# First modulations in eight strips of rows, share transfers three turns later as single steps, weights split behind the opening rope pair

## The chip, the cores and the metric

One core of a Trainium2 chip (trn2). The metric is the device time of one execution in microseconds (us), as the median of several runs. Five engines work beside each other: TensorE (PE in the profile; PEld is its weight loads), VectorE (DVE), ScalarE (ACT), GpSimd (POOL) and SyncE (SP), which here issues nearly all DMAs. Each walks its own list of instructions in order, and semaphores tie them together.

## The reference, cut to what matters

x is 1024 tokens by 1024 features, fp32. Two blocks follow each other, the first of two layers (a short convolution, then dilated attention), the second of latent attention with a top-k choice and of a gated feed-forward. The change touches the start of the first layer and the heads of the second.

```python
def adaln_pre_norm(x, c, g, w_mod, b_mod):
    mod = jax.nn.silu(c) @ w_mod + b_mod
    shift, scale, gate = jnp.split(mod, 3, axis=-1)
    h = rms_norm(x, g, NORM_EPS) * (1.0 + scale[:, None, :]) + shift[:, None, :]
    return h, gate
...
def dilated_mixer(h, w_in, w_out, cos, sin):
...
    q, k, v, z = jnp.split(h @ w_in, [G * E, 2 * G * E, 2 * G * E + E], axis=-1)
    q = apply_rope(q.reshape(B, S, G, H, Dh), cos, sin)
    k = apply_rope(k.reshape(B, S, G, H, Dh), cos, sin)
...
    for g in range(G):
        r = DIL_RATES[g]
...
        o, lse = banded_attention(to_strided(q[:, :, g], r)[:, :, :, None],
                                  to_strided(k[:, :, g], r), to_strided(v, r), half)
...
    wts = jax.nn.softmax(jnp.stack(lses, axis=0), axis=0)
    o = jnp.sum(wts[..., None] * jnp.stack(outs, axis=0), axis=0)
    y = o.reshape(B, S, E).astype(h.dtype) * jax.nn.silu(z)
    return y @ w_out
```

So the first layer can't start its projection before shift and scale are there (2048 of the 3072 columns of a 1024 by 3072 matrix, 8.39 MB). In the second layer each of 8 heads attends three times (rates 1, 4 and 16), and the three results are weighted by a softmax over their log-denominators, the *shares*: 3 numbers for each head and token.

## The kernel before, in words

A class `Plan` writes one list of steps for the whole program, and every engine's function (`tensor`, `vector`, `scalar`, `gpsimd`, `sync`) walks the same list and emits its part of each step, with waits on what earlier steps have signalled. The order of the steps is thus the order of each engine's instructions. A step may have parts on several engines.

*Products.* A product is fp32 by splitting: h and w are each a high part and the rest, and three matmuls make one (h_hi with w_hi, h_lo with w_hi, h_hi with w_lo, L1154). A weight item is a block of 1024 rows by 128 columns (512 KB). `load_next` puts its DMA on SP's queue into one of 3 buffers w_raw (L2229, `RAW`); `hand_on` adds its split: w_hi on ScalarE (L1809), w_lo on GpSimd (L2122), into one of 2 places (`SPLIT`). Items that are modulations (w_mod, ada_w) are not split; their column sums are made from w_raw by VectorE, GpSimd or TensorE, between the products. `take_block` takes the next item for a product, and `look_ahead` hands items on until one behind the taken is split, though never past the second behind the last taken. `product` (L403) has two token halves of 24 matmuls each; in the middle and at the end of each half it calls `next_waiting`, which in the dilated layer is one *turn* of a calendar. A turn is so 12 matmuls of a product, and what the calendar adds between them. `product_pair` (L414) makes the two opening items of a stage together; for the rope pair each of its four role steps (one per item and half) also counts a turn.

*The opening.* `setup` (L523) loads the parameters, the first two of 16 column blocks `w_own` of w_mod, x in 8 pieces of 128 rows by 4 KB, then the other 14 blocks, all on SP's queue. A block is 1024 rows of 512 bytes. The blocks are shared out by turn (`line`): three of five to TensorE (8 matmuls of one column, L1171), one to VectorE (multiply by silu(c) and add in halves, L1452 to L1459), one to GpSimd (L2130 to L2137), whose results TensorE still adds up over the partitions (L1179). Between them stand the transpositions of x (`turn_x`, L1194, copied out by ScalarE, L1816), the squares (ScalarE L1826) with their sums (VectorE L1476), the sum over features (`token_sums`, TensorE L1203), root and reciprocal, its spread over the partitions (VectorE L1503, TensorE L1210), the gain (VectorE L1464), and then the norm: `norm_wide` (VectorE L1512), h_hi (ScalarE) and h_lo (VectorE L1518, GpSimd L2153), from which the first product reads.

*The heads.* `dilated` (L580) fills the calendar with 32 turns for each head (`TURNS`). While TensorE makes the products of the next head (rope q and k, with the swap of halves on ScalarE L1896 and L1897, and the multiplications and the sum on VectorE L1585, L1591, L1596), the calendar adds for head `hd`, at base b = 32 hd:
- scores with their exponentials at b+10 to b+28, v transposed (`v_turn`, TensorE L1288) at b+28 on;
- `stat_turn` at b+30: the row maxima and sums are turned (TensorE L1230), copied out (ScalarE L1922) and parked in DRAM by SP;
- `stat_gather` at b+31: SP fetches them in seven pieces (L2253, L2256, L2259) into `sheet`, ordered by token;
- `mix` at b+33: the softmax over three rates on 8 partitions (VectorE L1628 to L1643, exponential on ScalarE L1927), and, in the same step, SP parks the shares in DRAM (L2266) once `mix` is done;
- `share_gather` at b+35: SP fetches them (L2272 to L2278);
- `share_turn` at b+36: ScalarE sorts the sheet (L1935), TensorE turns it (L1241), VectorE copies it out (L1651);
- `scale` (VectorE L1660), `p_turn` (TensorE L1249) and `values` (L1271) from b+37, b+38 and b+40 on, `gate` (L1667) at b+51.

The last head's late steps stand beside the first products of the layer's second weight (`out`). SP's queue is in order: a park that waits for `mix` holds up the weight loads that stand behind it.

## Time and profile before

| | |
|---|---|
| median of 3 runs | 3253.71 us (3251.84 to 3255.67) |
| the profiled execution | 3268.65 us, of which the span is 3266.9 |
| mean granted TensorE clock | 0.934 |
| busy: TensorE matmul, weight load | 2916.2 us (89%), 2340.4 us (72%) |
| busy: VectorE, ScalarE, GpSimd | 1510.6 (46%), 1071.6 (33%), 996.3 us (30%) |
| DMA | 185.29 MB, mean 57 GB/s over the span |
| opening, up to the first product | 0 to 93.3 us |

The span is the time from the first to the last instruction that the profiler saw; the execution's own time is that and what lies around it. Busy times are sums over an engine's instructions, and overlap between engines. A clock of 1.00 is TensorE at full speed; a share below it says how far the chip throttled it. The times of all views count from the span's start.

### The profile page before, as it was taken

The numbers are of one execution on the slowest core, as the hardware profiler recorded it, in microseconds if no ns is written. First come the engines' busy times: TensorE is split into PE (matmuls) and PEld (weight loads), VectorE is DVE, ScalarE is ACT, GpSimd is POOL, SyncE is SP. The second block draws the span as 40 slices with busy tenths as digits, with TensorE's granted clock in tenths as the row PEclk, the third lists the DMA queues.
The fourth block names the chain that finished last, engine by engine and source line by source line (L and its number), as shares of the span: only waits on it lengthen the run. The fifth ranks groups of instructions, "written<-read, shape, count | busy, mean of one in ns | idle before, by whom it ended". The sixth has DMA issues, their size and how long they took to land.

```text
span 3266.9 us, 34200 instructions
## 1 busy us (share of the span) xinstructions
PE 2916.2 (89%) x13257; PEld 2340.4 (72%) x13257; DVE 1510.6 (46%) x2759; ACT 1071.6 (33%) x2030; POOL 996.3 (30%) x682
## 2 busy tenths in 40 slices
PE   5899999699998899998979879776689999999998
PEld 5777877477787787877867546544477788888886
DVE  3544354445354453453544269799834122212124
ACT  2311112343333433433434336543243212212122
POOL 2322222343343343333322324222032323323231
PEclk8899999899999999999989878889899999999998
DMA  6222322222222122122221211000021111111211
GB/s 189 55 81 68 87 78 71 100 79 62 56 59 60 54 64 55 54 65 54 65 73 28 75 32 41 3 1 1 1 76 34 50 47 51 43 55 39 59 40 64
DMA packets 318267, 185.29 MB, mean 57 GB/s; under 512 B 11870, under 2 KB 313498, under 8 KB 317850
## 3 DMA queue, kind: packets, MB, share of 16 engines
q1 hardware_dynamic: 318106, 183.11, 19.5%
q8 instruction: 105, 1.72, 0.2%
q14 instruction: 56, 0.46, 0.0%
HBM read 169.80 MB, written 13.28 MB: 56 GB/s over the span
## 4 chain that ended last, share of the span: by engine, by line
PE 72%; DVE 14%; DMA 4%; ACT 4%; issue 3%; POOL 2%; SPq 1%; DVEq 0%; ACTq 0%; POOLq 0%
PE psum L1154 59%; DVE work_t L1718 4%; DVE top_t L1716 4%; PE psum L1271 3%; PE psum L1220 2%; DMA w_raw_t<-in_conv_w_in 1%; DMA w_raw_t<-in_dil_w_in 1%; PE psum L1249 1%; POOL w_lo_t L2122 1%; PE psum L1403 1%; PE psum L1347 1%; DVE w_raw_t L1455 1%; PE psum L1210 1%; PE psum L1373 1%; PE psum L1171 1%
## 5 line engine op out<-in xcount | busy, mean ns | idle before, releaser
L1154 PE MATMUL psum<-h_hi_t,w_hi_t 128*128 128x512 f32 x2576 | 1054.3, 409 | 75.3 <-POOL w_lo_t L2122 50.8
L1154 PE MATMUL psum<-h_hi_t,w_lo_t 128*128 128x512 f32 x2576 | 1020.5, 396 | 0.0
L1154 PE MATMUL psum<-h_lo_t,w_hi_t 128*128 128x512 f32 x2576 | 1019.5, 396 | 0.0
L2122 POOL TENSOR_TENSOR w_lo_t<-w_raw_t,w_hi_t 128x1024 fp32r<-128x1024 f32 (+4 forms) x223 | 481.1, 2158 | 1650.6 <-ACT w_hi_t L1809 1650.6
L1154 PEld LDWEIGHTS psum<-h_hi_t,w_hi_t 128*128 128x128 f32 x2576 | 494.6, 192 | 191.8 <-issue 61.8
L1154 PEld LDWEIGHTS psum<-h_hi_t,w_lo_t 128*128 128x128 f32 x2576 | 493.1, 191 | 108.2
L1154 PEld LDWEIGHTS psum<-h_lo_t,w_hi_t 128*128 128x128 f32 x2576 | 495.2, 192 | 98.9 <-issue 0.8
L1809 ACT ACTIVATE w_hi_t<-w_raw_t 128x1024 fp32r<-128x1024 f32 (+4 forms) x223 | 211.4, 948 | 528.5 <-DMA w_raw_t<-in_conv_w_in 248.2
L1537 DVE SCALAR_TENSOR_TENSOR x_t<-psum,mod_t,x_t 128x512 f32<-128x512 f32 x128 | 95.9, 750 | 305.6 <-PE psum L1154 305.5
L1585 DVE TENSOR_TENSOR rot_t<-psum,cos_t 128x512 f32<-128x512 f32 x96 | 66.3, 690 | 245.2 <-PE psum L1154 225.5
L1716 DVE MAX8 top_t<-work_t 128x8 f32<-128x384 f32 (+5 forms) x192 | 171.3, 892 | 5.0
L1718 DVE MATCH_REPLACE8 work_t<-top_t,work_t 128x384 f32<-128x384 f32 (+5 forms) x192 | 168.1, 875 | 0.0
L1915 ACT ACTIVATE prob_t<-prob_t,stat_t 128x256 f32<-128x256 f32 (+2 forms) x192 | 88.2, 460 | 239.3 <-DVE stat_t L1620 239.3
L1154 PE MATMUL psum<-f_hi_t,w_hi_t 128*128 128x512 f32 x352 | 136.9, 389 | 0.0
L1154 PE MATMUL psum<-f_lo_t,w_hi_t 128*128 128x512 f32 x352 | 136.9, 389 | 0.0
L1154 PE MATMUL psum<-f_hi_t,w_lo_t 128*128 128x512 f32 x352 | 136.9, 389 | 0.0
L1383 PE MATMUL psum<-x_t,q_t 128*128 128x512 f32 (+3 forms) x192 | 91.5, 594 | 46.2 <-DVE w_stat_t L1746 41.6
L1896 ACT ACTIVATE swp_t<-psum 64x512 f32<-64x512 f32 x96 | 57.1, 594 | 212.7 <-DVE rot_t L1585 212.2
L1776 DVE TENSOR_SCALAR f_cv_t<-u_pad_t,par_b_t 128x1024 f32<-128x1024 f32 x22 | 16.6, 754 | 233.2 <-ACT u_pad_t L2096 233.2
L2175 POOL TENSOR_TENSOR work_t<-work_t,relu_t 128x512 f32<-128x512 f32 (+1 forms) x70 | 75.0, 1088 | 158.6 <-ACT relu_t L2048 158.6
L1403 PEld LDWEIGHTS psum<-v_tok_l_t,w_prob_t_t 128*128 128x128 f32 x576 | 81.2, 216 | 49.5 <-ACT w_prob_t_t L2062 32.3
L1591 DVE TENSOR_TENSOR swp_t<-swp_t,sin_t 128x512 f32<-128x512 f32 x96 | 72.3, 753 | 94.8 <-ACT swp_t L1897 94.0
(230 smaller groups left out, 4019.9 us busy)
## 6 DMA issues: line engine op xcount, KB each, us to landing
w_raw_t<-in_dil_w_in SPq DMA_DIRECT2D x64, 512.0 KB, 4.4
w_raw_t<-in_ada_w SPq DMA_DIRECT2D x48, 512.0 KB, 5.6
w_raw_t<-in_f_w_in SPq DMA_DIRECT2D x44, 512.0 KB, 3.8
w_raw_t<-in_conv_w_in SPq DMA_DIRECT2D x32, 512.0 KB, 4.5
w_raw_t<-in_w_mod SPq DMA_DIRECT2D x32, 512.0 KB, 5.7
w_own_t<-in_w_mod SPq DMA_DIRECT2D x16, 512.0 KB, 7.5
x_park<-x_t SPq DMA_DIRECT2D x2, 4096.0 KB, 13.5
x_t<-x_park SPq DMA_DIRECT2D x16, 512.0 KB, 5.9
```

The costliest lines, as they stand in the source:

```text
L1154: done = e.matmul(bank_of(room), wp[:, s, k, :], ap[:, k, half_of(h)], start=(k == 0 and i == 0), stop=(k == kt - 1 and i == 2))
L1271: done = e.matmul(to, v_tok[g][0:n, ch, :], prob_t[0:n, j % 2, s, q0:q0 + n_q], start=(s == 0 and j in (0, 2)), stop=(j == BUNDLES - 1 and ...
L1383: done = e.matmul(bank_of(room)[:, a0:z0], q_all[:, hd, i * P:(i + 1) * P], k_all[:, hd, a0:z0], start=True, stop=True)
L1403: done = e.matmul(blocks_of(room)[:, s % 4, :], w_prob_t[:, s % 2, j, :], v_tok_l[:, j, hd * P:(hd + 1) * P], start=(j == 0), stop=(j == i))
L1537: e.scalar_tensor_tensor(out=x[:, d, half_of(h)], in0=bank_of(room), scalar=mod[:, gate_col:gate_col + 1], in1=x[:, d, half_of(h)], op0=AL ...
L1591: e.tensor_tensor(sines, sines, sin[:, half_of(h)], ALU.mult).then_inc(*up("rope_sin", gi, j, h))
L1716: e.max(top8[:, :], scores).then_inc(*up("top8", i, r))
L1718: e.match_replace(scores, top8[:, :], scores, TAKEN).then_inc(*up("taken", i, r))
L1809: e.activation(w_hi[:, s, 0:kt, :], w_raw[:, n % RAW, 0:kt, :], ACT.Copy).then_inc(*up("w_hi", n))
L1915: e.activation(row, row, ACT.Exp, bias=stat[:, hd % 2, 2, c:c + 1], scale=D_SCALE, accum_out=stat[:, hd % 2, 1, c:c + 1]).then_inc(*up("p_ ...
L2122: e.tensor_tensor(w_lo[:, s, 0:kt, :], w_raw[:, n % RAW, 0:kt, :], w_hi[:, s, 0:kt, :].bitcast(F32), ALU.subtract).then_inc(*up("w_lo", n))
L2175: e.tensor_tensor(o, o, relu[:, u, 0:z0 - a0], ALU.add).then_inc(*up("score_sum", i, hh, u))
```

## The change

Three places of the plan and what they need on the engines.

1. *Opening.* The 16 column blocks become 8 strips of 128 rows by 2048 columns (8 KB in a row, 1.05 MB each), loaded by the new step `load_mod`; with two weight loads ahead of the strips 6 and 7. ScalarE issues the loads of x. VectorE multiplies each strip by its silu(c) and adds it to one sum of 128 by 2048 (`mod_rows`); one step `mod_first` adds that over the partitions with 16 matmuls of one column and adds the bias. ScalarE squares x by rows of tokens and sums in the same instruction (`square_rows`), so `token_sums` is gone here, and root, reciprocal and spread come before the last two strips. The splits of the first two weights are handed on there too.
2. *Heads.* Everything behind `stat_turn` gets later turns, and the two parks become steps of their own on SP (`stat_park`, `share_park`): stat_turn 30, stat_park 31, stat_gather 32, mix 34, share_park 36, share_gather 37, share_turn 39, scale from 40, p_turn from 41, values from 43, gate 54.
3. *Opening pair.* In `product_pair` the places of both weights count as free at once behind the products, and for the rope pair `look_ahead` is called there, ahead of the rope steps.

```diff
@@ product_pair
+        for n in blocks:
+            self.slot_free[self.slot[n]] = ("product", n, 1)
+        if roles[0][0] == "rope":
+            self.look_ahead()
         for n, (role, key) in zip(blocks, roles):
-            self.slot_free[self.slot[n]] = ("product", n, 1)
             for h in range(NH):
@@ setup
+        for k in range(KD):
+            self.add("load_mod", k)
+            if k == KD - 3:
+                self.load_next()
+                self.load_next()
         while self.load_next():
             pass
...
-        for j in range(2 * KD):
-            line = ("pe", "v", "pe", "g", "pe")[j % 5]
-            if line == "pe":
-                self.add("mod_pe", j, self.take(self.all_banks, "mod", j))
-            else:
-                self.modulation(line, j, 0, ("own", j))
...
-        self.finish_sum()
+        for i in range(NT):
+            for u in range(2):
+                self.add("turn_x", i, u, self.take(self.all_banks, "x_in", i, u))
+            self.add("square_rows", i)
+        for k in range(KD - 2):
+            self.add("mod_rows", k)
+        for h in range(NH):
+            self.add("root", "x", 0, h, D)
+        self.x_rooms = [self.spread("x", 0, h, ("xn", "x", h, KD - 1)) for h in range(NH)]
+        self.hand_on()
+        self.hand_on()
+        for k in range(KD - 2, KD):
+            self.add("mod_rows", k)
+        self.add("mod_first", self.take(self.all_banks, "mod", 2 * KD - 1))
         self.add("gain", 0, KD, "norm_g", 0)
@@ conv
-        self.hand_on()
-        self.hand_on()
-        self.modulated_norm("x", 0, 0)
+        for h in range(NH):
+            self.norm_half("x", h, 0, 0, 0, self.x_rooms[h])
@@ dilated
-                at(b + 37 + j, self.add, "scale", hd, j)
-                at(b + 38 + j, p_turn, hd, j)
-                at(b + 40 + j, values, hd, j)
+                at(b + 40 + j, self.add, "scale", hd, j)
+                at(b + 41 + j, p_turn, hd, j)
+                at(b + 43 + j, values, hd, j)
...
-            at(b + 31, self.add, "stat_gather", hd)
-            at(b + 33, self.add, "mix", hd)
-            at(b + 35, self.add, "share_gather", hd)
-            at(b + 36, lambda: self.add("share_turn", hd, self.take(st_banks, "share", hd)))
-            at(b + 51, lambda: self.add("gate", hd, o_room[hd]))
+            at(b + 31, self.add, "stat_park", hd)
+            at(b + 32, self.add, "stat_gather", hd)
+            at(b + 34, self.add, "mix", hd)
+            at(b + 36, self.add, "share_park", hd)
+            at(b + 37, self.add, "share_gather", hd)
+            at(b + 39, lambda: self.add("share_turn", hd, self.take(st_banks, "share", hd)))
+            at(b + 54, lambda: self.add("gate", hd, o_room[hd]))
@@ tensor
-                elif kind == "mod_pe":
...
+                elif kind == "mod_first":
...
+                    for c in range(2 * KD):
+                        done = e.matmul(bank_of(room)[:, c:c + 1], first_acc[:, c * P:(c + 1) * P], ones[:, 0:1], start=True, stop=True)
@@ vector
+                elif kind == "mod_rows":
...
+                        e.scalar_tensor_tensor(out=first_acc, in0=w_first[:, k, :], scalar=silu_c[:, k:k + 1], in1=first_acc,
+                                               op0=ALU.mult, op1=ALU.add).then_inc(*up("mod_rows", k))
@@ scalar
+                if kind == "begin":
+                    for i in range(NT):
+                        e.dma_start(x_rows[:, i, :], ins["x"][0, i * P:(i + 1) * P, :]).then_inc(*landed("x%d" % i, "in"))
...
+                elif kind == "square_rows":
...
+                    e.activation(spare, x_rows[:, i, :], ACT.Square, accum_out=factor[:, 1, i:i + 1]).then_inc(*up("square_rows", i))
@@ sync
-                    for j in range(2):
-                        e.dma_start(w_own[j][:, :, :], block_of(ins["w_mod"][0], j)).then_inc(*landed("own%d" % j, j))
-                    for i in range(NT):
-                        e.dma_start(x_rows[:, i, :], ins["x"][0, i * P:(i + 1) * P, :]).then_inc(*landed("x%d" % i, "in"))
-                    for j in range(2, 2 * KD):
-                        e.dma_start(w_own[j][:, :, :], block_of(ins["w_mod"][0], j)).then_inc(*landed("own%d" % j, j))
+                elif kind == "load_mod":
+                    k, = a
+                    e.dma_start(w_first[:, k, :], ins["w_mod"][0, k * P:(k + 1) * P, 0:2 * D]).then_inc(*landed("first%d" % k))
...
-                elif kind == "stat_turn":
-                    hd, _ = a
+                elif kind == "stat_park":
+                    hd, = a
...
-                elif kind == "mix":
+                elif kind == "share_park":
```

The first place where the order moves is VectorE's in the opening, from its last modulation block of before to the norm (`w_own` are the blocks, `mod_acc` a partial sum, `par_a` parameters, `mod` the finished modulations, `factor` the reciprocal roots). Before:

```order
L1452 TENSOR_TENSOR w_own_t<-w_own_t,silu_c_t 128x1024
L1455 TENSOR_TENSOR w_own_t<-w_own_t 128x512
L1455 TENSOR_TENSOR w_own_t<-w_own_t 128x256
L1459 TENSOR_TENSOR mod_acc_t<-w_own_t 128x128
L1441 TENSOR_TENSOR mod_t<-psum,par_a_t 128x1
L1437 TENSOR_TENSOR mod_t<-psum,par_a_t 128x1
L1441 TENSOR_TENSOR mod_t<-psum,par_a_t 128x1
L1437 TENSOR_TENSOR mod_t<-psum,par_a_t 128x1 x2
L1441 TENSOR_TENSOR mod_t<-psum,par_a_t 128x1
L1464 SCALAR_TENSOR_TENSOR gain_t<-mod_t,par_a_t 128x8
L1482 RECIPROCAL factor_t<-factor_t 128x4 x2
L1503 TENSOR_TENSOR norm_wide_t<-ident_t,factor_t 128x512 x2
```

After (`w_first` are the strips, `norm_acc` the sum that they share):

```order
L1449 TENSOR_SCALAR norm_acc_t<-w_first_t,silu_c_t 128x2048
L1452 SCALAR_TENSOR_TENSOR norm_acc_t<-w_first_t,silu_c_t,norm_acc_t 128x2048 x5
L1503 RECIPROCAL factor_t<-factor_t 128x4 x2
L1524 TENSOR_TENSOR norm_wide_t<-ident_t,factor_t 128x512 x2
L1452 SCALAR_TENSOR_TENSOR norm_acc_t<-w_first_t,silu_c_t,norm_acc_t 128x2048 x2
L1458 TENSOR_TENSOR mod_t<-psum,par_a_t 128x16
L1485 SCALAR_TENSOR_TENSOR gain_t<-mod_t,par_a_t 128x8
L1533 SCALAR_TENSOR_TENSOR norm_wide_t<-x_t,gain_t,psum 128x512 x2
```

All modulations come out in one addition over 16 columns, and the reciprocals and their spread have moved ahead of the last two strips.

The second place is SP's queue from the last piece of a head's statistics on, through its shares. Before:

```order
L2259 DMA sheet_t<-stat_park 8x2x128
L2266 DMA share_park<-sheet_t 8x384
L2272 DMA sheet_t<-share_park 8x8x16
L2275 DMA sheet_t<-share_park 4x2x64 x2
L2278 DMA sheet_t<-share_park 8x128
L2229 DMA w_raw_t<-in_dil_w_in 128x8x128
L2229 DMA w_raw_t<-in_ada_w 128x8x128
```

After:

```order
L2289 DMA sheet_t<-stat_park 8x2x128
L2259 DMA w_raw_t<-in_dil_w_in 128x8x128
L2259 DMA w_raw_t<-in_ada_w 128x8x128
L2296 DMA share_park<-sheet_t 8x384
L2302 DMA sheet_t<-share_park 8x8x16
L2305 DMA sheet_t<-share_park 4x2x64 x2
L2308 DMA sheet_t<-share_park 8x128
```

The two weight loads, which stood behind the five transfers of the shares, stand ahead of them.

The third place is ScalarE behind the opening rope pair, around the next weight's split (three more pairs of swaps stand ahead of these rows in both kernels). Before:

```order
L1896 ACTIVATE swp_t<-psum 64x512
L1897 ACTIVATE swp_t<-psum 64x512
L1809 ACTIVATE w_hi_t<-w_raw_t 128x1024 x2
L1896 ACTIVATE swp_t<-psum 64x512
L1897 ACTIVATE swp_t<-psum 64x512
L1915 ACT_TABLE_LOAD
```

After:

```order
L1929 ACTIVATE swp_t<-psum 64x512
L1930 ACTIVATE swp_t<-psum 64x512
L1832 ACTIVATE w_hi_t<-w_raw_t 128x1024 x2
L1929 ACTIVATE swp_t<-psum 64x512
L1930 ACTIVATE swp_t<-psum 64x512
L1948 ACT_TABLE_LOAD
```

Only the line numbers differ: the split stands where it stood.

## Rows read from the trace of the kernel before

**Rows 1.** TensorE's waits, whole span: who waited for whom, us in total, times, longest.
```profile
PE psum L1241 <- ACT sheet_t L1935: 61.3, 8, 8.5
...
PE psum L1154 <- POOL w_lo_t L2122: 50.8, 17, 25.1
...
PE psum L1179 <- DVE mod_acc_t L1459: 29.6, 5, 8.4
```

**Rows 2.** Table by stretch: from:to, length, busy us of each engine, clock, DMA share, GB/s.
```profile
21.00:42.00 21.00, 17.26 (x83) 17.26 (x84) 0.63 (x4) 4.18 (x7) 8.23 (x7) 1.00 1.17 285
...
883.60:889.60 6.00, 5.97 (x17) 4.98 (x18) 0.18 (x1) 0.00 (x0) 5.77 (x5) 0.50 0.00 0
```

**Rows 3.** Timeline of the opening: start, us, engine, line, operation, [idle before].
```profile
0.74 0.39 SPq L2209 DMA_DIRECT2D ident_t<-in_identity  x1
...
71.41 3.29 DVE L1452 TENSOR_TENSOR w_own_t<-w_own_t,silu_c_t 128x1024 f32<-128x1024 f32 x1
...
84.03 3.55 PE L1203 MATMUL psum<-ones_t,norm_acc_t 128*128 128x1 f32 x16
...
90.90 1.41 DVE L1512 SCALAR_TENSOR_TENSOR norm_wide_t<-x_t,gain_t,psum 128x512 f32<-128x512 f32 x2 [1.63 <-PE psum L1210]
...
93.33 0.77 PE L1154 MATMUL psum<-h_hi_t,w_hi_t 128*128 128x512 f32 x1 [0.77 <-DVE h_lo_t L1518]
```

**Rows 4.** DMA view of 9 to 21 us, in 40 equal slices.
```profile
GB/s 343 346 307 282 299 319 297 328 328 341 396 396 396 382 410 396 410 396 410 437 410 437 437 410 437 410 410 410 410 423 396 423 437 423 410 410 423 382 423 411
...
DMA packets 2237, 4.66 MB, mean 389 GB/s; under 512 B 141, under 2 KB 1235, under 8 KB 2237
```

**Rows 5.** Timeline of VectorE in the feed-forward.
```profile
2529.15 2.60 DVE L1779 SCALAR_TENSOR_TENSOR f_cv_t<-u_pad_t,par_b_t,f_cv_t 128x1024 f32<-128x1024 f32 x2
```

**Rows 6.** Groups by line and shape, 0 to 94 us: busy us, mean ns.
```profile
L1816 ACT ACTIVATE x_t<-psum 128x512 f32<-128x512 f32 x16 | 9.2, 595 | 41.2 <-PE psum L1194 41.2
...
L2122 POOL TENSOR_TENSOR w_lo_t<-w_raw_t,w_hi_t 128x1024 fp32r<-128x1024 f32 x2 | 5.6, 2804 | 1.5 <-ACT w_hi_t L1809 1.5
```

**Rows 7.** Timeline of SP's queue, head 1.
```profile
863.86 0.46 SPq L2259 DMA_DIRECT2D sheet_t<-stat_park  x1
...
873.78 0.28 SPq L2266 DMA_DIRECT2D share_park<-sheet_t  x1
...
876.80 0.46 SPq L2278 DMA_DIRECT2D sheet_t<-share_park  x1
...
877.30 0.40 SPq L2229 DMA_DIRECT2D w_raw_t<-in_dil_w_in  x1
```

**Rows 8.** Timelines of VectorE, GpSimd and ScalarE, head 1.
```profile
867.31 0.82 DVE L1628 TENSOR_TENSOR sheet_t<-sheet_t 8x256 f32<-8x256 f32 x1
...
868.80 0.47 POOL L2137 TENSOR_TENSOR mod_acc_t<-w_raw_t 128x128 f32<-128x128 f32 x1
...
881.90 1.06 ACT L1809 ACTIVATE w_hi_t<-w_raw_t 128x1024 fp32r<-128x1024 f32 x1 [4.85 <-DMA w_raw_t<-in_dil_w_in]
```

**Rows 9.** Timeline of TensorE, heads 1 and 7.
```profile
869.58 0.60 PE L1288 MATMUL psum<-ident_t,v_t_t 128*128 128x128 f32 x4
...
883.63 1.44 PE L1241 MATMUL psum<-ident_t,sheet_t 24*128 24x24 f32 x6 [7.96 <-ACT sheet_t L1935]
...
1660.43 1.44 PE L1241 MATMUL psum<-ident_t,sheet_t 24*128 24x24 f32 x6 [5.44 <-ACT sheet_t L1935]
```

**Rows 10.** The chain that ended last: one product at full clock.
```profile
172.59 11.03 PE psum L1154 x48
```

**Rows 11.** The statistics' transfers, from issue to landing.
```profile
DMA to landing us min/median/max: 1.8/1.8/2.7
```

**Rows 12.** Timeline of VectorE, head 1, dense turns.
```profile
916.40 4.37 DVE L1660 TENSOR_SCALAR prob_t<-prob_t,share_t 128x256 f32<-128x256 f32 x2
```

**Rows 13.** Timelines of ScalarE and TensorE at the opening rope pair.
```profile
640.77 1.06 ACT L1809 ACTIVATE w_hi_t<-w_raw_t 128x1024 fp32r<-128x1024 f32 x1
...
644.54 0.76 PE L1154 MATMUL psum<-h_hi_t,w_hi_t 128*128 128x512 f32 x1 [25.06 <-POOL w_lo_t L2122]
```

68 lines of the change are left out of this document (37 added, 31 removed).

## The prediction

> **What bounds the kernel now.** The page's first part has TensorE busy for most of the span, so a change pays where TensorE stands still, or where it runs at half its clock. The view of TensorE's waits names the places [rows 1]: 61.3 us ahead of the share turn (L1241), in 8 waits, one for each head; 50.8 us ahead of products for a split weight, half of it in a single wait of 25.1 us; and in the opening 29.6 us for VectorE's modulation parts. The table by stretch [rows 2] shows that after a share wait the granted clock is 0.50 for 6 us (1.2 instead of 2.4 GHz). The opening lasts 93.3 us, to the first product. The rest of the kernel (conv, latent attention, feed-forward) the change leaves alone.
>
> **Part 1, the opening.** Now its order is a zigzag between engines, though its weights had arrived long before. The first product starts at 93.33 [rows 3]. The change replaces 16 column blocks by eight strips of 128 rows and 8 KB per partition, which VectorE adds into one sum as they land, and moves x to ACT's queue. Three chains must end.
> - *Transfers.* x is 4.19 MB and the strips are 8.39 MB; two weight blocks (1.05 MB) go ahead of strips 6 and 7. While x's rows of 4 KB flowed, 389 GB/s moved on average and 437 in the best slices [rows 4], and 285 while blocks with rows of 512 bytes did [rows 2]. No row has 8 KB; I take 389, the nearest, with 285 and 437 as bounds. 12.58 / 389 is 32.3 us, 1.05 / 285 is 3.7 us. SP's first issue stands at 0.74 us [rows 3]; with ACT issuing x then, I let the flow start at 2.5. The last strip is there at 38.5 (at 285 throughout: 50).
> - *VectorE.* A multiply-add over 1024 columns takes 1.30 [rows 5] (two in 2.60). Over 2048 it is this minus its fixed part of about 0.2, doubled, plus 0.2: 2.35 us. A strip comes about every 2.7 us, so only the last is exposed: 38.5 + 2.35 is 40.9. GpSimd splits the two blocks meanwhile at 2.80 us each [rows 6], and beside such a split a VectorE multiply of 1024 columns took 3.29 us [rows 3]; up to 2 us more, of which I take 0.4: 41.3.
> - *ScalarE* has 16 copies of 0.595 [rows 6] and eight squares over 1024 columns, about 1.1 each by its 0.595 for 512: some 19 us from 9 on, so it is done near 29 and hidden by the transfers; its eight issues of x end before the parameters are turned. If the transfers were twice as fast it would be the bound.
>
> Then 16 matmuls of one column, 3.55 by 16 of the same form [rows 3], the bias and gain, two small operations (0.4), and from the first norm operation to the first product 2.43 (90.90 to 93.33 [rows 3]): 41.3 + 3.55 + 0.4 + 2.43 is 47.7, with about 0.2 for hand-overs 47.9. **The term is 93.3 - 47.9 = -45.4 us**, between -34 (285 GB/s throughout) and -49 (437 GB/s, no contention). The two splits are over by then, at about 37. What follows, the norm of both halves and the first pair, is unchanged.
>
> The Trainium skill (DMA: Bandwidth & Descriptors, Where 436 GB/s comes from) says that the HBM side, about 358 GB/s, binds a transfer between HBM and SBUF. The row of 389 is above that, so the trace doesn't agree. By the rule the long rows would take 35.1 us, and the total would be 2.8 us higher.
>
> **Part 2, the share transfers.** SP's queue is the cause, not the transfers alone. The statistics have been fetched by 864.3; then SP stands at the park of the shares, which waits for VectorE's mix, until 873.78, and only behind the share transfers issue the two weight loads, at 877.30 [rows 7]. The first was free to go when GpSimd's sum of a modulation ended, at 869.27 [rows 8]. ScalarE has the split of that weight ahead of the share sort, and so waits until 881.90 [rows 8]; TensorE arrives at 875.67 (883.63 - 7.96) and turns the shares at 883.63 [rows 9]. The change sets the loads ahead of the share park, and the share turn three turns later.
> - TensorE's pace: from 869.58 (turn 34) to 875.67 (turn 36) it is 3.05 us a turn with a transposition in the first [rows 9]; turns 36 to 39 have only products, 12 matmuls each at the 0.23 of 48 in 11.03 [rows 10], so 2.76. It arrives at 875.67 + 8.3 = 883.9.
> - The shares: the mix starts after a rope sum that now stands ahead of it, some 2.6 us of swap and sum later than 867.31 [rows 8], at 869.9. Its length to the park was 6.47; so the park issues at 876.4 at the latest. From park to the issue of the last fetch it was 3.02 (873.78 to 876.80 [rows 7]), landing takes 1.8 for such small transfers [rows 11], the sort of two small copies 0.6: 881.8. The shares are ready 2.1 us ahead of TensorE. The wait goes.
> - Behind the park SP now holds the fetches and the loads of turn 40, which wait for a GpSimd sum of about 886 in any case. The weight load issues at 869.3, lands at 873.7, is split by 880.5, and is needed at about 887.
>
> For seven heads the waits are 61.3 less the last head's 5.44 [rows 9]: 55.9 us. Behind each, 6 us at half the clock [rows 2] hold 3 us of work: 7 x 3.0 is 21 us that come back because the clock stays up. In the last head the turns are short, 1.4 us each, since they hold 6 matmuls. TensorE arrives 4.1 later, the shares about 2 later: a wait of 3 to 4 us stays, with products that came behind it now ahead. I take -2.5. 55.9 + 21 + 2.5: **the term is -79 us**, between -84 and, if every head kept a wait of 3 us and with it the slow clock, -37.
>
> The p turns, values and the gate come three turns later too. They run beside the next head's scores for nine turns instead of six. Now such turns have VectorE at up to 4.37 us for one pair of scalings when GpSimd works beside it [rows 12], and TensorE still waits for nothing there. I cost it at nothing; its cover is the one turn between scaling and transposition.
>
> **Part 3, weights behind the opening rope pair.** TensorE stands 25.06 us because ScalarE splits the next weight only after four rope swaps, at 640.77 [rows 13]. The new call looks as if it moved that split forward. It doesn't: the look-ahead hands on blocks up to two behind the last taken, and those two are modulations, which aren't split. The third, the rope weight, is handed on by the modulation that follows, behind the swaps, as before; the order printed for ScalarE is the same in both kernels. SP's loads there are the same too. **The term is 0.**
>
> **The sum.** -45.4 - 79 + 0 is -124.4 us. The profiled execution took 3268.65 us (span 3266.9), so 3144.3. The median of the three runs is 15 us below that, 3253.71; the same difference gives **3129 us**.
>
> **Rivals.**
> - *Half hidden.* The mix is held up on VectorE, or the sort on ScalarE, by more than the 2.1 us of slack, and TensorE still waits at the share turn. [...] Against: GpSimd's work ends at 869.3, before the new mix. With 3 us left in seven heads, 7 x 6.0 is 42: 3171 us. Chance 0.14.
> - *The opening is later.* The strips' multiply-adds beside the splits, or slower strips, cost 4 to 8 us: 3135. For it the 3.29; against it, the splits end before the last strip. Chance 0.12. The Trainium skill (GPSIMD Engine Reference, Specifications) has GpSimd's SBUF interfaces shared with VectorE, in contention when a VectorE operation has two SBUF inputs, as the strips' have; the 3.29 agrees. By it the two strips that meet a split would be stretched as well, 2 us on the total.
> - *Part 3 works after all*, through a weight wait that I misread: up to the 25.1 us less the 8 that the rope sums need, -16.5: 3113. Against it stands the printed order. Chance 0.04.
> - *Slower than before.* In the nine dense turns VectorE has, per turn, a pair of scalings (1.2), half of a score bundle and half of the rope work, some 2.8 us of TensorE's 3.1. Should contention raise that above 3.1, TensorE waits for VectorE in each turn. To eat 124 us and 6.5 more over seven heads of nine turns, a turn would have to grow by 2.1 us, beyond 5.2. 3260 us or more. One 4.37 shows that it can happen once, not in nine turns running. Chance 0.02.
>
> The forecast itself gets 0.62; 0.06 is left for smaller mixtures between it and the first rival.
>
> **Range and chances.** Below: 4 us of a faster opening and a few more of clock, to 3116; part 3 lies just outside. Above: the late opening, and the half-hidden shares with up to 2 us a head, to 3160. A measurement of this kernel can tell about 0.2%, 6.5 us, from no change. Every case but the last is faster by more: faster 0.97, same 0.01, slower 0.02.
>
> **What would show it.** The first product at 44 to 51 us; VectorE's eight strip operations at 1.3 and 2.3 to 2.5, the last ending 2 to 4 us after the last strip. No wait at the share turn in heads 0 to 6, 3 to 4 us in head 7, and a clock of 1.00 where 0.50 stood. The wait behind the rope pair unchanged at about 25 us. It is wrong if the share turn still waits on ScalarE's sheet, if a new wait of TensorE for VectorE's scaled rows takes its place, or if the first product is later than 55.

## The result and the profile after

| | before | after |
|---|---|---|
| median | 3253.68 us (3251.84 to 3255.67, 4 runs) | 3164.07 us (3163.66 to 3165.13, 4 runs) |
| ratio | | 0.9726, 95% interval 0.9714 to 0.9738 |
| profiled execution's span | 3266.9 us | 3162.4 us |
| mean granted clock | 0.934 | 0.948 |

The change makes the kernel 89.6 us faster. The forecast was 124.4 us (3129, range 3116 to 3160), so the time lies 4 us above the range. The direction was right, and the likeliest case was not: what came is mostly the first rival, "half hidden".

In the view of TensorE's waits of the changed kernel (who waited for whom, us in total, times, longest) the share turn has moved to L1252 and the split's wait to L1166; the rows of before are [rows 1].

```profile
PE psum L1166 <- POOL w_lo_t L2155: 45.0, 16, 23.3
...
PE psum L1252 <- ACT sheet_t L1968: 20.5, 8, 2.8
...
PE psum L1260 <- DVE prob_t L1680: 1.4, 2, 0.8
```

The share wait has fallen from 61.3 to 20.5 us, and not to about 3. In seven heads it is 2.79 us each, in the last 0.99. The last head's wait was forecast at 3 to 4 us and is smaller, too. The wait for VectorE's scaled rows (L1260) is small: the later, denser turns cost next to nothing, as forecast.

The timeline of the opening (start, us, engine, line, operation; in brackets the idle time before) shows the last two strips, GpSimd's two splits, the sum over the partitions and the first product [rows 3]:

```profile
36.57 2.35 DVE L1452 SCALAR_TENSOR_TENSOR norm_acc_t<-w_first_t,silu_c_t,norm_acc_t 128x2048 f32<-128x2048 f32 x1 [2.07 <-DMA w_first_t<-in_w_mod]
39.15 4.12 DVE L1452 SCALAR_TENSOR_TENSOR norm_acc_t<-w_first_t,silu_c_t,norm_acc_t 128x2048 f32<-128x2048 f32 x1 [0.23 <-DMA w_first_t<-in_w_mod]
...
43.42 6.96 PE L1182 MATMUL psum<-ones_t,norm_acc_t 128*128 128x1 f32 x32 [5.74 <-DVE norm_acc_t L1452]
53.33 0.77 PE L1166 MATMUL psum<-h_hi_t,w_hi_t 128*128 128x512 f32 x1 [2.95 <-DVE h_lo_t L1539]
...
L2155 POOL TENSOR_TENSOR w_lo_t<-w_raw_t,w_hi_t x2: 2570/3508/4446, 34.1 to 36.7; 128x1024 fp32r<-128x1024 f32 x2
```

The last row is the view of one tile, min/median/max in ns. The first product starts at 53.33 in place of 93.33. The last strip was there at about 39.1 (38.5 forecast), so the choice of the rate was good: the view of the DMAs has a mean of 377 GB/s from 6 to 42 us. But its multiply-add took 4.12 us, where the one before took 2.35, and the sum over the partitions 6.96 us, where 3.55 was forecast. ScalarE's squares ended at 31.3, where 29 was forecast, and stayed hidden.

For the heads, the timelines of SP, VectorE, ScalarE and TensorE around the share turn of head 1 [rows 7 to 9]:

```profile
814.23 0.40 SPq L2259 DMA_DIRECT2D w_raw_t<-in_dil_w_in  x1
...
820.10 0.30 SPq L2296 DMA_DIRECT2D share_park<-sheet_t  x1
...
823.18 0.46 SPq L2308 DMA_DIRECT2D sheet_t<-share_park  x1
...
828.53 0.68 DVE L1605 TENSOR_TENSOR rot_t<-psum,cos_t 128x512 f32<-128x512 f32 x1
...
829.24 0.59 ACT L1929 ACTIVATE swp_t<-psum 64x512 f32<-64x512 f32 x1 [3.91 <-DVE rot_t L1605]
829.86 0.59 ACT L1930 ACTIVATE swp_t<-psum 64x512 f32<-64x512 f32 x1
830.47 0.64 ACT L1968 ACTIVATE sheet_t<-sheet_t 24x128 f32<-24x128 f32 x2
...
831.25 0.81 PE L1252 MATMUL psum<-ident_t,sheet_t 24*128 24x24 f32 x6 [2.79 <-ACT sheet_t L1968]
```

The chain that the prediction was about ends in time. The weight load issues at 814.23, ahead of the park, and is no longer held up. The last fetch of the shares issues at 823.18; with the 1.8 us of [rows 11] it has landed before 825.5. TensorE arrives at 828.46 (831.25 less 2.79), some 3 us after the shares have landed. With the sort's 0.6 that leaves 2.4 us of slack, near the 2.1 forecast. Yet it waits. The sort stands in ScalarE's queue behind the two rope swaps of the half product that has just ended, and these wait for VectorE's multiplication (828.53), which waits for that same product's end. So 0.69 + 0.59 + 0.59 + 0.64 us and the hand-overs lie between TensorE's arrival and its share turn. Behind it the table by stretch (length, busy us of PE, PEld, DVE, ACT, POOL, clock, DMA share, GB/s) still has TensorE at half its clock, but for some 3 us instead of 6 [rows 2]:

```profile
832.80:835.80 3.00, 3.00 (x8) 2.34 (x7) 1.34 (x4) 0.41 (x1) 0.00 (x0) 0.50 1.05 289
```

And the wait behind the opening rope pair [rows 13] stands as forecast, 23.35 us in place of 25.06:

```profile
596.03 0.77 PE L1166 MATMUL psum<-h_hi_t,w_hi_t 128*128 128x512 f32 x1 [23.35 <-POOL w_lo_t L2155]
```

### The profile page after: what moved, and what is told of

Its sections match the earlier page's. It is cut to its first block, busy times and chain, and to the rows that moved or that the text cites. A ratio compares the mean times of both kernels' runs of the same rounds, so it can differ in the third digit from the quotient of the medians.

```text
span 3162.4 us, 33803 instructions
## 1 busy us (share of the span) xinstructions
PE 2860.6 (90%) x13101; PEld 2287.1 (72%) x13101; DVE 1509.3 (48%) x2726; ACT 1072.4 (34%) x2030; POOL 990.1 (31%) x670
## 4 chain that ended last, share of the span: by engine, by line
PE 75%; DVE 13%; issue 3%; ACT 3%; DMA 2%; POOL 2%; SPq 1%; DVEq 0%; ACTq 0%; POOLq 0%
PE psum L1166 62%; DVE work_t L1738 4%; DVE top_t L1736 4%; PE psum L1282 3%; PE psum L1231 2%; PE psum L1260 1%; DMA w_raw_t<-in_conv_w_in 1%; POOL w_lo_t L2155 1%; PE psum L1414 1%; PE psum L1358 1%; PE psum L1299 1%; DVE w_raw_t L1476 1%; PE psum L1221 1%; PE psum L1384 1%; DVE w_raw_t L1473 1%
## 5 line engine op out<-in xcount | busy, mean ns | idle before, releaser
L1166 PE MATMUL psum<-h_hi_t,w_hi_t 128*128 128x512 f32 x2576 | 1047.7, 407 | 74.1 <-POOL w_lo_t L2155 45.0
L1166 PE MATMUL psum<-h_hi_t,w_lo_t 128*128 128x512 f32 x2576 | 1016.7, 395 | 0.0
L1166 PE MATMUL psum<-h_lo_t,w_hi_t 128*128 128x512 f32 x2576 | 1015.8, 394 | 0.0
L1166 PEld LDWEIGHTS psum<-h_hi_t,w_hi_t 128*128 128x128 f32 x2576 | 491.9, 191 | 189.6 <-issue 53.5
L1166 PEld LDWEIGHTS psum<-h_hi_t,w_lo_t 128*128 128x128 f32 x2576 | 490.9, 191 | 107.2
L1166 PEld LDWEIGHTS psum<-h_lo_t,w_hi_t 128*128 128x128 f32 x2576 | 492.1, 191 | 98.0 <-issue 0.5
L1166 PE MATMUL psum<-f_hi_t,w_hi_t 128*128 128x512 f32 x352 | 136.9, 389 | 0.0
L1166 PE MATMUL psum<-f_lo_t,w_hi_t 128*128 128x512 f32 x352 | 136.9, 389 | 0.0
L1166 PE MATMUL psum<-f_hi_t,w_lo_t 128*128 128x512 f32 x352 | 136.9, 389 | 0.0
L1394 PE MATMUL psum<-x_t,q_t 128*128 128x512 f32 (+3 forms) x192 | 94.6, 612 | 45.8 <-DVE w_stat_t L1766 41.1
L1611 DVE TENSOR_TENSOR swp_t<-swp_t,sin_t 128x512 f32<-128x512 f32 x96 | 69.4, 723 | 101.6 <-ACT swp_t L1930 101.0
L1616 DVE TENSOR_TENSOR qk_t<-rot_t,swp_t 128x512 f32<-128x512 f32 x96 | 113.2, 1179 | 3.3
```

The lines of the kernel that those rows point to most:

```text
L1166: done = e.matmul(bank_of(room), wp[:, s, k, :], ap[:, k, half_of(h)], start=(k == 0 and i == 0), stop=(k == kt - 1 and i == 2))
L1394: done = e.matmul(bank_of(room)[:, a0:z0], q_all[:, hd, i * P:(i + 1) * P], k_all[:, hd, a0:z0], start=True, stop=True)
L1616: e.tensor_tensor(to, cosines.rearrange("p (i c) -> p i c", c=r), sines.rearrange("p (i c) -> p i c", c=r), ALU.add).then_inc(*up("qk", gi ...
```

## The experiments

The ratios are to the kernel before, run beside each on the same chip; its median was 3253.7, 3254.1, 3261.6 and 3252.9 us in the four comparisons, so times of different comparisons are set side by side through the ratios (1 per mille is 3.25 us). An interval of 0.0015 either way is 5 us: differences of that size between two comparisons can't be told from none.

**The sort ahead of the swaps (sort_ahead).** A step of its own on ScalarE, one turn earlier:

```diff
+            at(b + 38, self.add, "share_sort", hd)
             at(b + 39, lambda: self.add("share_turn", hd, self.take(st_banks, "share", hd)))
...
-                elif kind == "share_turn":
-                    hd, room = a
+                elif kind == "share_sort":
+                    hd, = a
```

> The changed kernel still waits at the share turn, 2.79 us in each of heads 0 to 6. Theory Q (place in ScalarE's queue): the shares have landed some 5 us before; the sort stands behind the two swaps of the rope half that has just ended, and these wait for VectorE's multiplication (0.69 + 1.21 + 0.64 and hand-overs = 2.8 us). Here the sort is a step of its own one turn earlier, ahead of those swaps. Q expects no wait at the share turn, full clock behind it, and a time lower by 7 x (2.8 + 1.4) = 29 us: 3135 us (3128 to 3142). Rival L (the shares land too late, SP's and the DMA's chain is too slow): the wait stays at 2.8 us or more and the time at 3164.

Measured: 0.9665 (0.9651 to 0.9679), median 3144.53 us. Theory Q holds, and L falls: the share wait is gone in heads 0 to 6, and the clock behind it is 1.00. These are its timeline at head 1, its table by stretch behind it, and its view of waits:

```profile
823.93 0.84 PE L1253 MATMUL psum<-ident_t,sheet_t 24*128 24x24 f32 x6
```

```profile
824.50:830.50 6.00, 6.00 (x29) 4.90 (x29) 2.44 (x6) 1.19 (x2) 2.37 (x3) 1.00 0.33 92
```

```profile
PE psum L1261 <- DVE prob_t L1681: 10.0, 7, 1.9
```

The gain is 20 us, not the 29 that Q priced. The last row is as large as the difference: a wait of 10.0 us in sum that was 1.4 in the changed kernel. TensorE, some 3 us earlier in each head, gets to the rows that it turns before VectorE has scaled them. Why this costs more here than in turn_38, which has 3.9 us of the same wait at nearly the same pace, no run tells.

**The share turn at 38 (turn_38).** One number, 39 to 38; all else is kept.

> Share turn, with its sort, one turn earlier (38), in the middle of a half, so that no swap of a half just ended stands right ahead of the sort; the turns of all other steps are kept. TensorE arrives some 2.8 us earlier. Q expects a wait of 0.3 to 1.2 us (landing at about 425 in a turn, sort 0.64 us, TensorE there within the same microsecond) and 3135 to 3150 us. Rival L expects the wait to grow by the 2.8 us by which TensorE arrives earlier, to 5.6 us, and 3180 us.

("425 in a turn" should read 825.5 us in head 1.) Measured: 0.9663 (0.9647 to 0.9680), median 3141.99 us. Q again: the wait is 0.41 us in heads 0 to 6 where L wanted 5.6, and the clock behind it stays at 1.00. The shares were on time for even the earlier turn. The sort still stands behind two swaps there (818.00 and 0.59 us, then the sort at 818.62), but they belong to a half product that ended a turn earlier, so the sort has already begun when TensorE arrives (819.01).

```profile
819.41 0.81 PE L1252 MATMUL psum<-ident_t,sheet_t 24*128 24x24 f32 x6 [0.40 <-ACT sheet_t L1968]
```

```profile
819.40:825.40 6.00, 5.99 (x29) 5.09 (x30) 3.44 (x5) 1.19 (x2) 4.72 (x4) 1.00 0.00 0
```

The wait of the last head, where no swaps stand ahead of the sort and the turns are short, grew from 0.99 to 2.68 us. Behind it the clock is 0.50 for 6 us:

```profile
1543.25:1549.25 6.00, 6.00 (x17) 4.98 (x18) 4.41 (x18) 0.00 (x0) 0.00 (x0) 0.50 1.02 411
```

**SP's order undone, the three turns kept (park_in_mix).**

```diff
             at(b + 34, self.add, "mix", hd)
-            at(b + 36, self.add, "share_park", hd)
-            at(b + 37, self.add, "share_gather", hd)
+            at(b + 34, self.add, "share_park", hd)
+            at(b + 34, self.add, "share_gather", hd)
```

> The three later turns are kept; on SP the park and the four fetches of the shares stand again ahead of the two weight loads, as before the change. My account: the first load issues at about 823.7 in head 1 in place of 814.2, lands at 828.1, and ScalarE, which has the split of that weight ahead of the swaps and the sort, waits for it; the share wait becomes 4 to 5 us in place of 2.8, and the time 3164 + 7 x 2.2 = 3179 us (3172 to 3190). Rival: the three turns do it all and SP's order is worth nothing: 3164 us, wait 2.8 us.

Measured: 0.9869 (0.9849 to 0.9889), median 3211.13 us. Both expectations were wrong about the size: without SP's new order the three later turns bring nothing that the time shows. The share wait is 8.3 to 9.0 us in heads 0 to 6 and 61.8 in sum (before: 61.3), and the time is that of the new opening alone (next). Only the last head is better off, with 0.98 us where the kernel before waits 5.44: there the three later turns are enough. The timelines of SP, ScalarE, VectorE and TensorE at head 1:

```profile
826.19 0.41 SPq L2259 DMA_DIRECT2D w_raw_t<-in_dil_w_in  x1
...
830.34 1.06 ACT L1832 ACTIVATE w_hi_t<-w_raw_t 128x1024 fp32r<-128x1024 f32 x1 [5.73 <-DMA w_raw_t<-in_dil_w_in]
...
832.66 1.70 DVE L1611 TENSOR_TENSOR swp_t<-swp_t,sin_t 128x512 f32<-128x512 f32 x1 [6.00 <-ACT swp_t L1930]
834.40 2.27 DVE L1616 TENSOR_TENSOR qk_t<-rot_t,swp_t 128x512 f32<-128x512 f32 x1
836.59 0.68 DVE L1605 TENSOR_TENSOR rot_t<-psum,cos_t 128x512 f32<-128x512 f32 x1
...
838.53 0.64 ACT L1968 ACTIVATE sheet_t<-sheet_t 24x128 f32<-24x128 f32 x2
...
839.32 1.44 PE L1252 MATMUL psum<-ident_t,sheet_t 24*128 24x24 f32 x6 [8.28 <-ACT sheet_t L1968]
```

The load of the weight issues at 826.19, its split waits 5.73 us, and behind the split stand the swaps of the half before; VectorE's multiplication (L1611) and sum (L1616) of that half, stretched to 1.70 and 2.27 us, hold up the next multiplication to 836.59, and only then come the last swaps and the sort. The expectation had counted ScalarE's queue and left out VectorE's steps between two swaps: some 4 us.

**The opening alone (opening_alone).** The new opening, with the heads' calendar and SP's order of before.

```diff
-                at(b + 40 + j, self.add, "scale", hd, j)
-                at(b + 41 + j, p_turn, hd, j)
-                at(b + 43 + j, values, hd, j)
+                at(b + 37 + j, self.add, "scale", hd, j)
+                at(b + 38 + j, p_turn, hd, j)
+                at(b + 40 + j, values, hd, j)
...
+            at(b + 30, self.add, "stat_park", hd)
+            at(b + 31, self.add, "stat_gather", hd)
+            at(b + 33, self.add, "mix", hd)
+            at(b + 33, self.add, "share_park", hd)
+            at(b + 35, self.add, "share_gather", hd)
+            at(b + 36, lambda: self.add("share_turn", hd, self.take(st_banks, "share", hd)))
+            at(b + 51, lambda: self.add("gate", hd, o_room[hd]))
```

> New opening, turns and SP order of the heads as before the change. If the gain of the opening is what the traces show (first product at 53.3 in place of 93.3), the time is 3253.7 - 40 = 3214 us (3210 to 3218), with 8 waits of 5.4 to 8.5 us at the share turn. If the two parts interact (part of the opening's gain given back in the conv stage, or heads that gain from something else), it differs from 3214 by more than 4 us.

Measured: 0.9865 (0.9850 to 0.9879), median 3209.84 us. So the opening is worth 44 us, and the heads the rest: (0.9865 - 0.9726) x 3253.7 = 45 us. The 4 us by which 44 is more than the first product shows lie inside the interval, which is 5 us either way.

**The kernel before, profiled again (before_again).**

> The kernel before, unchanged, profiled a second time. The first profile lies 15 us above the median of its runs. If that was chance, this profile has a span near 3252, the conv stage (first product to the end of the long wait behind the rope pair) takes some 543 us in place of 551, and the share waits are 61 us in sum again. If the profile of this kernel is always long, the span is 3264 to 3268 and the conv stage 551 again, and the new opening itself shortens that stage.

Measured: 3260.04 us, on the chip whose median is 3261.6. Neither case fits whole. This profile isn't long against its chip, and the share waits are 61.4 us again. The stage between the first product and the end of the opening rope pair took 523.2 us (90.2 to 613.4), and in the first profile 526.2 (93.3 to 619.5). In eight profiles with the new opening (two of the changed kernel, sort_ahead, turn_38, park_in_mix, opening_alone, opening_late_split and opening_scale_first) it took 515.5 to 520.2. So the first profile was some 3 us longer there than the second, and the stage seems to be 3 to 8 us shorter behind the new opening; two profiles of the kernel before are few for this, and why it should be so no run here tells.

**The split really put ahead (split_ahead).** Part 3 as its words say it: items are handed on until one that is split is among them.

```diff
         if roles[0][0] == "rope":
-            self.look_ahead()
+            while not any(self.items[m].split for m in range(blocks[-1] + 1, self.n_split)):
+                self.hand_on()
+            while self.load_next():
+                pass
```

> The changed kernel, but behind the opening rope pair items are handed on until one that is split is among them, ahead of the rope steps. My account of part 3: the change's call handed on only the two modulations, so TensorE still waits 23.35 us, to 596.0. Now ScalarE has this split ahead of the first swap, can start it when the pair's products end at about 572 and GpSimd is done near 576. Expected: the long wait falls from 23.4 to 3 to 8 us and the time by 12 to 20 us, to 3148 us (3143 to 3153). Rival: the rope sums, which start only when the tables are there at 580.3 and last to 593.7, or the PSUM banks that they hold, set the end, and the wait comes back under another name: 3160 to 3164 us.

Measured: 0.9677 (0.9661 to 0.9693), median 3153.76 us; against the changed kernel's 0.9726 that is 16 us, in the middle of what was expected (the two ratios come from different comparisons, with 4 and 5 us either way). The wait of 23.35 is gone, and TensorE works without a pause until it wants the first scores, whose sums the rope still owes. TensorE's and VectorE's timelines:

```profile
596.19 1.83 PE L1234 MATMUL psum<-qk_t 128*128 128x192 f32 x4 [13.93 <-DVE qk_t L1619]
...
582.78 0.69 DVE L1608 TENSOR_TENSOR rot_t<-psum,cos_t 128x512 f32<-128x512 f32 x1 [18.34 <-DMA pair_m_t<-in_pair_mask]
```

The rival was half right: a part of the wait comes back under another name, behind the last of the rope's tables (18.34 us on VectorE). In the changed kernel VectorE waits for that table as well (17.31 us), and in the kernel before (19.04 us): the swaps that held up the split there were late because of it.

**The second split late (opening_late_split).**

```diff
+                    if n == 1:
+                        q.wait_ge(*at("mod_rows", KD - 1))
                     q.wait_ge(*at("w_hi", n))
```

> The changed kernel, but GpSimd's split of the second weight waits for the last strip's multiply-add. Theory C (contention): VectorE's last multiply-add took 4.12 us in place of 2.35 because GpSimd's split ran beside it. Expected: 2.35 us, GpSimd's two splits 2.5 to 2.8 us each in place of 2.57 and 4.45, and the first product at 51.6 in place of 53.3. Rival: the last multiply-add is slow for another reason (the strip's last rows were still landing): it stays near 4.1 us and the first product at 53.3. 1.7 us is too little to be seen in the time.

Measured: 3166.54 us (one run, in which 1.7 us can't be seen). Theory C holds in the trace: timelines of VectorE, GpSimd and TensorE.

```profile
38.40 2.35 DVE L1452 SCALAR_TENSOR_TENSOR norm_acc_t<-w_first_t,silu_c_t,norm_acc_t 128x2048 f32<-128x2048 f32 x1 [0.24 <-DMA w_first_t<-in_w_mod]
...
33.42 2.57 POOL L2157 TENSOR_TENSOR w_lo_t<-w_raw_t,w_hi_t 128x1024 fp32r<-128x1024 f32 x1 [32.98 <-ACT w_hi_t L1832]
40.83 2.35 POOL L2157 TENSOR_TENSOR w_lo_t<-w_raw_t,w_hi_t 128x1024 fp32r<-128x1024 f32 x1 [4.84 <-DVE norm_acc_t L1452]
...
40.90 6.96 PE L1182 MATMUL psum<-ones_t,norm_acc_t 128*128 128x1 f32 x32 [4.02 <-DVE norm_acc_t L1452]
50.80 0.77 PE L1166 MATMUL psum<-h_hi_t,w_hi_t 128*128 128x512 f32 x1 [2.95 <-DVE h_lo_t L1539]
```

Beside VectorE's last two strips the second split took 4.45 us and the last strip 4.12; apart from each other they take 2.35 each. The first product comes 2.5 us earlier, of which 0.75 is a last strip that landed earlier.

**Scale first (opening_scale_first).** The last strip in two halves, the sum over the partitions in two times 16 passes:

```diff
-        self.add("mod_first", self.take(self.all_banks, "mod", 2 * KD - 1))
+        self.add("mod_first", 1, self.take(self.all_banks, "mod_scale"))
         self.add("gain", 0, KD, "norm_g", 0)
+        self.add("mod_first", 0, self.take(self.all_banks, "mod", 2 * KD - 1))
...
+                        for part in ((slice(D, 2 * D), slice(0, D)) if k == KD - 1 else (slice(0, 2 * D),)):
+                            done = ("mod_half",) if k == KD - 1 and part.start else ("mod_rows", k)
+                            e.scalar_tensor_tensor(out=first_acc[:, part], in0=w_first[:, k, part], scalar=silu_c[:, k:k + 1],
+                                                   in1=first_acc[:, part], op0=ALU.mult, op1=ALU.add).then_inc(*up(*done))
```

> Late split as in opening_late_split, and the last strip in two halves of 1024 columns, scale first: TensorE adds the scale half over the partitions while VectorE makes the shift half, and VectorE adds the bias of each half apart. If the 32 passes of 0.22 us (6.96 us in all, where 3.55 was forecast) are TensorE's own time and start 1.05 us earlier, the first product comes at 53.3 - 1.75 - 1.05 = 50.5, and the time is lower by 2.8 us: 3161 us, inside what a comparison can tell. If the passes are bound by something else, it stays at 51.6 or later.

Measured: 0.9712 (0.9698 to 0.9727), median 3165.63 us; the changed kernel's 0.9726 lies inside the interval. The trace shows the step:

```profile
39.85 6.96 PE L1183 MATMUL psum<-ones_t,norm_acc_t 128*128 128x1 f32 x32 [2.61 <-DVE norm_acc_t L1455]
49.40 0.77 PE L1167 MATMUL psum<-h_hi_t,w_hi_t 128*128 128x512 f32 x1 [2.59 <-DVE h_lo_t L1547]
```

The passes start 1.05 us earlier than in opening_late_split and last as long, so it isn't VectorE that paces them, and the first product comes at 49.40.

**Together.** Four kernels side by side: the changed kernel, the three gains in one, the same with the last head's share turn back at 39, and last with the tables loaded ahead of x's parking.

> The changed kernel, unchanged, on the chip of the three runs beside it, since chips differ (the median of the kernel before was 3253.7, 3254.1 and 3261.6 in the three comparisons so far). Expected: a ratio of 0.9726 to the kernel before, within 0.0015, and in the trace 8 share waits with 20.5 us in sum and the long wait of 23.3 us.

> turn_38, split_ahead and opening_scale_first in one kernel. If the three gains lie in different stretches they add up: 21 + 16 + 4 = 41 us below the changed kernel, ratio 0.960 (0.958 to 0.963), 3123 us where the kernel before takes 3253.7. If they pay for each other (the earlier split brings the heads into another phase, or the share wait comes back), the ratio is 0.965 or more. In the last head the share wait is 2.7 us with half the clock behind it, as in turn_38.

> As all_three, but the share turn of the last head, where no swaps stand in ScalarE's queue and the turns are short, stays at 39. Expected: its wait 1.0 us in place of 2.7 and no slow clock behind it, 1.7 + 1 us: ratio lower by 0.0008, which the trace shows and the times hardly do.

```diff
-            at(b + 39, lambda: self.add("share_turn", hd, self.take(st_banks, "share", hd)))
+            at(b + (39 if hd == HEADS - 1 else 38), lambda: self.add("share_turn", hd, self.take(st_banks, "share", hd)))
```

> As all_three_last_39, and SP issues the tables of the rope (cos, sin, the masks) ahead of the 4.19 MB of x that it parks in DRAM. In split_ahead TensorE waited 13.9 us at the first scores for the rope's sums, and VectorE 18.3 us for the last table (in place at 582.8). If the tables are what holds the rope up, they are there some 9 us earlier, VectorE starts when the first product of the pair ends, and the wait at the first scores falls from 13.9 to 4 to 6 us: 9 us less than all_three_last_39, ratio 0.957, 3112 us at 3253.7. Rival: the four rope steps of 3.3 us each set the end by themselves, or x's park is awaited by something ahead of the heads: the wait stays at 12 us or more.

```diff
-                    e.dma_start(x_park, x[:, :, :]).then_inc(*landed("park", "dil"))
...
                     e.dma_start(pair_m[:, :], ins["pair_mask"]).then_inc(*landed("in_tables"))
+                    e.dma_start(x_park, x[:, :, :]).then_inc(*landed("park", "dil"))
```

| kernel | ratio (95%) | median us |
|---|---|---|
| changed kernel | 0.9733 (0.9719 to 0.9746) | 3165.01 |
| all_three | 0.9620 (0.9607 to 0.9633) | 3128.13 |
| all_three_last_39 | 0.9609 (0.9595 to 0.9622) | 3123.85 |
| tables_first | 0.9577 (0.9564 to 0.9590) | 3113.37 |

The three gains add up but for a tenth, less than the intervals leave open: 0.9733 - 0.9620 is 37 us where 41 were expected. The last head's turn back at 39 has its wait at 1.06 us again, where all_three has 2.66; 0.0011 lies inside the intervals. The tables bring 0.0032, 10 us, against 9 expected. The wait that was 13.93 us in split_ahead and 14.1 in all_three_last_39 is 6.11 here, and VectorE starts on the rope at 566.56:

```profile
582.02 1.83 PE L1235 MATMUL psum<-qk_t 128*128 128x192 f32 x4 [6.11 <-DVE qk_t L1627]
...
566.56 0.69 DVE L1616 TENSOR_TENSOR rot_t<-psum,cos_t 128x512 f32<-128x512 f32 x1 [8.47 <-DMA pair_m_t<-in_pair_mask]
```

## Why the prediction was right in its signs and short in its sum

**The opening, -45.4 forecast, -40.0 at the first product.** The transfers, the time of a strip's multiply-add and ScalarE's hidden work came nearly as worked out (the working of the multiply-add, 1.30 less 0.2, doubled, plus 0.2, gives 2.40; 2.35 was written and measured). The term of the sum that was mis-sized is "16 matmuls of one column, 3.55 by 16 of the same form". The row [rows 3] has x16 for `token_sums`, whose code issues 4 matmuls for each of two halves: 8. Each of these fp32 matmuls has two records, and the changed kernel's 16 matmuls have 32 records and take 6.96 us (x32 in the row of the changed kernel's opening), 3.4 us more than forecast. The granted clock is no rival for it: it is 0.50 behind both rows, 43.4 to 50.4 now and 83 to 88 before. The timeline of TensorE before even had a row with the right price, two blocks of 8 such matmuls:

```profile
76.77 6.96 PE L1171 MATMUL psum<-silu_c_t,w_own_t 128*128 128x1 f32 x32
```

The contention with GpSimd, "up to 2 us more, of which I take 0.4", was 1.77: 1.4 us. That the splits "are over by then, at about 37" was wrong: they were over at 41.1, the second stretched by the strip's own operation. The last strip itself was 0.6 us late. 3.4 + 1.4 + 0.6 is the 5.4 us that are missing.

**The shares, -79 forecast, -45 measured.** The step on SP and on the weight was right, and park_in_mix shows it from the other side: without the order on SP the later turns gain nothing in heads 0 to 6. What the order would bring without the later turns no run shows. The step that failed is the line "landing takes 1.8 for such small transfers, the sort of two small copies 0.6: 881.8. The shares are ready 2.1 us ahead of TensorE." It counted the sort from the landing of the data alone. Turn 36 is in the middle of a half product, turn 39 at its end, and at an end the plan writes the rope step of that half, with its swaps on ScalarE, ahead of the calendar's steps. So the moved step came behind two swaps that can't start before TensorE has arrived. Before, it stood behind the swaps of a half that had ended a turn earlier, and behind the weight's split. Sort_ahead and turn_38 each take away that one place in the queue, and the wait goes in heads 0 to 6, but for 0.41 us in turn_38. It is the same kind of wait as the one that the change removed (an in-order queue whose head waits for something else), one engine further on.

What it cost can be read over one period of the heads, from one share turn to the next (table by stretch; the rows of before, after and turn_38):

```profile
883.63:1013.34 129.71, 121.51 (x618) 102.54 (x618) 61.04 (x133) 50.04 (x110) 47.36 (x33) 0.96 0.22 58
```

```profile
831.25:954.35 123.10, 120.31 (x617) 101.39 (x618) 62.21 (x133) 50.36 (x110) 48.38 (x32) 0.99 0.23 62
```

```profile
819.41:938.98 119.57, 118.82 (x618) 100.35 (x618) 65.61 (x134) 50.28 (x110) 48.63 (x33) 1.00 0.23 63
```

Forecast was 11.0 us less for each head (8.0 of wait, 3.0 of clock). The change gives 6.6: 129.71 to 123.10. Turn_38 gives 10.1: 119.57. Its TensorE is busy 118.8 us where that of before is 121.5, so the slow clock had cost 2.7 us for each head and not 3.0, of which the change gets back 1.2. With head 1's period taken for all seven, the change falls short by 31 us: 7 x (11.0 - 6.6), most of it 7 x 2.8 of wait and 7 x 1.5 of half clock behind it. The first rival named the sort on ScalarE and had 0.14 of the chance. With 3 us left in seven heads it was right about the wait (2.79). But it priced each such head at 6.0 us, a full 3 us of slow clock behind the wait, where 4.4 was lost. So it came to 3171 us, 7 above the measurement, though it left the opening as forecast. In the last head the forecast was too low by some 2 us (0.99 us of wait, where 3 to 4 were expected).

**The opening rope pair, 0 forecast.** Right: the wait stands, and the printed order was the evidence. Split_ahead shows that the words of part 3 describe a real gain, 16 us by its ratio, and 16.5 was the price that the prediction put on that rival (its own terms, 25.1 less 8, give 17.1). What the prediction left out is why the swaps were late: VectorE waited 19.04 us for the last table.

**The dense turns** cost next to nothing at the pace of the changed kernel (1.4 us for L1260). At the pace of sort_ahead a wait of 10.0 us for VectorE's scaled rows does appear, so the cover was thin, but this is far from the 124 us of the rival that ends slower.

**The sum.** -45.4 and -79 become -40 and -48 with what was found (5.4 and 31 us less): -88, and -90 with the last head's 2, against 89.6 by the medians. That it comes out to the microsecond is in part luck, with the opening and the heads each told only to 5 us by their ratios. Between the two profiles the difference is 104.5 us, 15 more, as much as the first profile of the kernel before lay above its median. 6.9 us of it stand between the first product and the end of the rope pair (526.2 and 519.3), and most of the rest behind the last head's share turn: 1606.5 us before and 1590.7 now, of which three short turns, 4 us, have only moved ahead of it. That last stretch was 1603.0 in before_again and 1596.7 in opening_alone, so it differs by several us from profile to profile; why is open. The prediction took those 15 us off after its sum, and this was right.

The Trainium skill (DMA: Bandwidth & Descriptors, Where 436 GB/s comes from) puts the limit of a transfer between HBM and SBUF at about 358 GB/s. The changed kernel's 377 GB/s over 36 us, most of it in rows of 4 and 8 KB, is above it again. Its GPSIMD Engine Reference (Specifications) has GpSimd's SBUF interfaces shared with VectorE, in contention when a VectorE operation has two SBUF inputs, as the strips' have. The traces agree, with 4.12 and 4.45 us beside each other and 2.35 and 2.35 apart.

## What to carry to other kernels

When a step is moved to another turn, look at what the plan writes at that turn on every engine that the step uses, not only at when its data is there. A step of two small copies that finds itself behind another stage's work takes on all of that work's waits; a turn in the middle of a half product, or a step of its own one turn earlier, is worth some 20 us here. And before a row's count is used as a number of instructions, hold it against the loop in the code.

## What the runs showed of the hardware

- The clock behind a wait of TensorE: behind 7.96 us it was 0.50 (1.2 GHz) for 6 us, and behind 0.41 and 0.99 us it stayed at 1.00 (2.4 GHz). In between, the wait's length doesn't tell how long the slow clock lasts: behind the 2.79 us of the changed kernel's heads it began up to 2 us after the wait and mostly lasted some 3 us, but 6.7 us in head 3. Behind the 2.68 us of turn_38's last head it lasted 6 us. The row of head 3 in the changed kernel:

```profile
1078.40:1085.10 6.70, 6.70 (x19) 5.39 (x19) 1.97 (x5) 1.06 (x1) 1.37 (x1) 0.51 0.58 157
```

- A VectorE multiply-add over 128 by 2048 and a GpSimd subtraction over 128 by 1024, both with two inputs in SBUF, went as if they took turns. The strip that started first (36.57) took its 2.35 us, the split that started at 36.7 took 4.45 in place of 2.35, and the next strip (39.15) 4.12. The three were done in 6.70 us, where apart they sum to 7.05.
- An fp32 matmul of one column with a stationary side of 128 by 128 took 0.43 us (32 records in 6.96 us) at the granted clock 0.50. In the kernel before, 8 such matmuls took 3.55 us at 0.50 and 3.41 at 1.00, so the clock hardly mattered; once, at 43.63, 8 took 1.84 us, and why is open.
- The same kernel took a median of 3252.9 to 3261.6 us in four comparisons, so differences of a few us can't be told from runs of different comparisons without their ratios.
